# The recurrence's scores later and in one bank, rounded scaled queries later, and wide sums in rounded products

**Profile.** How to read it: one execution, slowest core, us unless ns; L and a number is a source line. 1 busy time by engine, 2 the same in 40 slices (tenths; PEclk the granted TensorE clock), 3 DMA queues, 4 the chain that set the end, 5 groups by cost and what they waited for, 6 DMA issues and landing times.

```text
span 1284.5 us, 16123 instructions
## 1 busy us (share of the span) xinstructions
PE 1272.7 (99%) x6217; PEld 1063.7 (83%) x6217; DVE 751.1 (58%) x1361; ACT 692.7 (54%) x1047; POOL 498.1 (39%) x207
## 2 busy tenths in 40 slices
PE   9999999999999999999999999999999999999998
PEld 7888888888887888888888888888888888888886
DVE  6656556552138356565668388888757556642442
ACT  5535544542235657666447578878655545462422
POOL 4453433434444332322345633343433333234530
PEclk9999999999999999999999999999999999999999
DMA  5732232324333232332143322222223222326411
GB/s 183 268 122 94 90 98 87 98 92 164 96 102 98 76 107 78 97 98 65 58 157 112 115 82 67 81 72 78 83 82 101 84 78 75 96 94 206 163 58 66
DMA packets 42588, 132.30 MB, mean 103 GB/s; under 512 B 6992, under 2 KB 9744, under 8 KB 42000
## 3 DMA queue, kind: packets, MB, share of 16 engines
q1 hardware_dynamic: 36416, 115.36, 28.5%
q10 hardware_dynamic: 6096, 15.92, 3.5%
HBM read 124.97 MB, written 10.49 MB: 105 GB/s over the span
## 4 chain that ended last, share of the span: by engine, by line
PE 83%; DVE 8%; ACT 6%; issue 2%; DMA 1%; POOL 0%; SPq 0%; ACTq 0%; DVEq 0%
PE banks L516 25%; PE banks L518 25%; PE banks L517 25%; PE banks L723 2%; PE banks L715 1%; PE banks L704 1%; ACT whi L1113 1%; DVE hd L2017 1%; DVE ylo L1783 1%; PE banks L630 1%; DMA raw<-w 1%; DVE hs L1984 1%; PE banks L965 1%; DVE nfull L1779 1%; ACT L1403 0%
## 5 line engine op out<-in xcount | busy, mean ns | idle before, releaser
L506 POOL TENSOR_TENSOR wlo<-raw,whi 128x1024 fp32r<-128x1024 f32 (+2 forms) x198 | 487.1, 2462 | 714.4 <-ACT whi L1113 714.2
L516 PE MATMUL banks<-hhi,whi 128*128 128x512 f32 x736 | 293.6, 399 | 0.2 <-DVE hlo L1830 0.2
L518 PE MATMUL banks<-hlo,whi 128*128 128x512 f32 x736 | 287.4, 390 | 0.0
L517 PE MATMUL banks<-hhi,wlo 128*128 128x512 f32 x736 | 287.1, 390 | 0.0
L1113 ACT ACTIVATE whi<-raw 128x1024 fp32r<-128x1024 f32 (+2 forms) x198 | 205.3, 1037 | 144.3 <-PE banks L518 77.7
L516 PE MATMUL banks<-yhi,whi 128*128 128x512 f32 x432 | 170.6, 395 | 0.2 <-DVE ylo L1783 0.2
L518 PE MATMUL banks<-ylo,whi 128*128 128x512 f32 x432 | 168.3, 390 | 0.0
L517 PE MATMUL banks<-yhi,wlo 128*128 128x512 f32 x432 | 168.2, 389 | 0.0
L518 PEld LDWEIGHTS banks<-hlo,whi 128*128 128x128 f32 x736 | 138.2, 188 | 30.0
L516 PEld LDWEIGHTS banks<-hhi,whi 128*128 128x128 f32 x736 | 138.3, 188 | 26.0 <-DVE hlo L1830 1.0
L517 PEld LDWEIGHTS banks<-hhi,wlo 128*128 128x128 f32 x736 | 138.6, 188 | 24.7
(11 more groups left out here) (407 smaller groups left out, 2258.6 us busy)
## 6 DMA issues: line engine op xcount, KB each, us to landing
raw<-w SPq DMA_DIRECT2D x193, 512.0 KB, 3.6
rel_tab<-relx ACTq DMA_DIRECT2D x1, 4096.0 KB, 20.1
tab<-rel_tab SPq DMA_DIRECT2D x16, 224.0 KB, 3.5
x<-xt ACTq DMA_DIRECT2D x1, 2048.0 KB, 9.3
x_kept<-x ACTq DMA_DIRECT2D x1, 2048.0 KB, 7.3
parts_kept<-mcg SPq DMA_DIRECT2D x8, 256.0 KB, 4.4
mgt<-parts_kept SPq DMA_DIRECT2D x8, 256.0 KB, 3.9
x<-x_kept ACTq DMA_DIRECT2D x1, 2048.0 KB, 10.5
```

Of the source, the lines that this page charges most:

```text
L506: nc.gpsimd.tensor_tensor(lo[:, begin:width], raw[:, n % 2, begin:width], f32(hi[:, begin:width]), ALU.subtract).then_inc(lo_done, 1)
L516: nc.tensor.matmul(dst, a[0], b[0], start=first, stop=False)
L517: nc.tensor.matmul(dst, a[1], b[0], start=False, stop=False)
L518: return nc.tensor.matmul(dst, a[0], b[1], start=False, stop=last)
```

**Starting point.**

| what | value |
|---|---|
| time, median of 3 runs | 1286.68 us (1286.53 to 1287.34) |
| the profiled execution | 1286.33 us, span 1284.5 us |
| TensorE (PE) busy | 1272.7 us, 99% of the span |
| VectorE (DVE), ScalarE (ACT), GpSimd (POOL) busy | 751.1, 692.7, 498.1 us |
| granted TensorE clock | 0.999 |
| PE's longest waits in total | 3.2 us in 6 waits, for `hqxlo` (L2056) |
| one head of the recurrence (812 to 840 us) | PE 27.42, DVE 23.90, ACT 22.02, POOL 10.89 of 28.00 us |
| the chain that ended last, by engine | PE 83%, DVE 8%, ACT 6% |
| that chain from 772 to 836 us, in the recurrence | only pieces of ACT, DVE and issue |
| TensorE's gap from one product's start to the next | 0.23 us at 512 columns, 0.15 us at 320 |

**Computes.**

```python
def hgrn2_recurrence(q, k, v, log_f):        # chunks of 32 tokens
    ...
    b = jnp.cumsum(log_f, axis=3)
    q_in = q * jnp.exp(b)
    k_in = k * jnp.exp(-b)
    k_out = k * jnp.exp(b_last - b)
    scores = jnp.einsum('nbhtk,nbhsk->nbhts', q_in, k_in)
    scores = jnp.where(causal, scores, 0.0)
    o_intra = jnp.einsum('nbhts,nbhsv->nbhtv', scores, v)

    def step(state, inp):
        q_n, k_n, v_n, dec_n = inp
        o_inter = jnp.einsum('bhtk,bhkv->bhtv', q_n, state)
        state = state * dec_n[..., None] + jnp.einsum('bhsk,bhsv->bhkv', k_n, v_n)
        return state, o_inter
    ...

def rms_norm_2(x, g):
    xf = x.astype(jnp.float32)
    y = xf * lax.rsqrt(jnp.mean(xf * xf, axis=-1, keepdims=True) + EPS)
    return (y * g.astype(jnp.float32)).astype(x.dtype)
```

**Modification.** The fourth score block (t = 3), which was made in two column groups in free columns of two banks, becomes one group of 320 columns in bank 3, where the first outputs also stand. The first score products move from step 5 to step 6, and blocks 0, 3 and 2 all come in step 7; the third state update, which goes to bank 3, now waits for the masking of the scores (`far1`). On VectorE the scaled queries `hqb` are made after the output sum of the head before, and no longer ahead of the low halves. On ScalarE their rounding (`hg_scaled`) moves from the end of `hg_halves` into the next round, behind `hg_low` and a `cut()`, ahead of the silu. The five wide sums of ones with diagonal blocks become two rounded products each, of the high and the low half of the factors. (The same edits in the other norms, and the names of the steps, are left out here.)

```diff
@@ -800,36 +808,31 @@
                     last = nc.tensor.transpose(bank[4][:, t * P:(t + 1) * P], hkb[:, t, :], ident)
                 last.then_inc(htP.did("kt"), 1)
 
-            def hg_block(s, t, cols=slice(0, P + CROSS)):
+            def hg_block(s, t):
                 keys = [u[:, t * P:(t + 1) * P] for u in hkos]
-                of, to = 5 * S + t * S, slice(HC + cols.start, HC + cols.stop)
-                if t == TT - 1:
-                    of = (5 * S if cols.start == 0 else 6 * S - CROSS) + CROSS + P
-                return mm3(banks[:, of + cols.start:of + cols.stop], keys, [u[:, t, to] for u in hqxs], True, True)
+                return mm3(bank[(5, 6, 7, 3)[t]][:, 0:CROSS + P], keys, [u[:, t, HC:] for u in hqxs], True, True)
 
             def hg_square(u):
                 pe.wait_ge(hoV.sem, hoV.at("sqlo", u))
                 if u < HH - 1:
                     pe.wait_ge(htA.sem, htA.at("z", u + 1))
-                nc.tensor.matmul(sum_bank(u), hones[:, :], hsqhi[:, :], start=True, stop=False)
-                nc.tensor.matmul(sum_bank(u), hones[:, :], hsqlo[:, :], start=False, stop=True).then_inc(hoP.did("ms"), 1)
+                nc.tensor.matmul(sum_bank(u), wones[:, :], hsqhi[:, :], start=True, stop=False)
+                nc.tensor.matmul(sum_bank(u), wones[:, :], hsqlo[:, :], start=False, stop=True).then_inc(hoP.did("ms"), 1)
 
             def hg_scores(r, k):
                 s, u = r - 1, r - 2
                 if k == 3:
                     hg_keys(s)
-                if k == 5:
+                if k == 6:
                     pe.wait_ge(hpV.sem, hpV.at("qlo", s))
                     if s >= 1:
                         pe.wait_ge(htV.sem, htV.at("far1", s - 1))
                     hg_block(s, 1)
-                    hg_block(s, 3, slice(CROSS, CROSS + P))
-                if k == 6:
+                if k == 7:
                     if s >= 1:
                         pe.wait_ge(hoV.sem, hoV.at("sum", s - 1))
                     hg_block(s, 0)
-                if k == 7:
-                    hg_block(s, 3, slice(0, CROSS))
+                    hg_block(s, 3)
                     if s >= 1:
                         pe.wait_ge(mzA.sem, mzA.at("z", s - 1))
                     hg_block(s, 2).then_inc(htP.did("scores"), 1)
...
@@ -842,6 +845,8 @@
                 if k == 3:
                     pe.wait_ge(htV.sem, htV.at("ktlo", s))
                 t = k - 3
+                if t == TT - 2:
+                    pe.wait_ge(htV.sem, htV.at("far1", s))
                 values = hv[s // TT][:, s % TT, t, :, :]
                 nc.tensor.matmul(update_pairs[t], hkts[0][:, t, :], values, start=True, stop=False)
                 last = nc.tensor.matmul(update_pairs[t][:, 0:P], hkts[1][:, t, :], values[:, 0, :], start=False, stop=True)
...
@@ -999,13 +1004,20 @@
 
             pe.wait_ge(mzA.sem, mzA.all())
             slab("g0", 0, bank[7], h)
-            pe.wait_ge(dnV.sem, dnV.at("diag"))
-            nc.tensor.matmul(bank[3], ones, ddiag[:, 0, :], start=True, stop=True)
-            pe.wait_ge(dnV.sem, dnV.at("sum"))
-            nc.tensor.matmul(bank[5], ones, ddiag[:, 1, :], start=True, stop=True).then_inc(dnP.did("wide"), 1)
+            pe.wait_ge(dnV.sem, dnV.at("diaglo"))
+            nc.tensor.matmul(bank[3], wones[:, :], lhi[:, QL, :], start=True, stop=False)
+            nc.tensor.matmul(bank[3], wones[:, :], llo[:, QL, :], start=False, stop=True).then_inc(dnP.did("wide0"), 1)
+
+            def second_wide(k):
+                if k == 1:
+                    pe.wait_ge(dnV.sem, dnV.at("cross3"))
+                    nc.tensor.matmul(bank[5], wones[:, :], lhi[:, QL + 1, :], start=True, stop=False)
+                    nc.tensor.matmul(bank[5], wones[:, :], llo[:, QL + 1, :], start=False,
+                                     stop=True).then_inc(dnP.did("wide1"), 1)
+
             pe.wait_ge(mcA.sem, mcA.at("gate", 0))
             pe.wait_ge(hoV.sem, hoV.all())
-            slab("pa", 0, bank[7], head_out)
+            slab("pa", 0, bank[7], head_out, between=second_wide)
             for r in range(MH):
                 ml_project(r)
                 if r >= 1:
...
@@ -1425,6 +1446,8 @@
                 nc.scalar.activation(hkos[0][:, :], hd[:, :], ACT.Copy).then_inc(hpA.did("kohi"), 1)
                 act.wait_ge(hpV.sem, hpV.at("three", r))
                 nc.scalar.activation(hqxs[0][:, :, HC:HX], hqx[:, :, HC:], ACT.Copy).then_inc(hpA.did("qhi"), 1)
+
+            def hg_scaled(r):
                 act.wait_ge(hpV.sem, hpV.at("qb", r))
                 nc.scalar.activation(hqbs[:, r % 2, :, 0, :], hqb[:, :, :], ACT.Copy).then_inc(hpA.did("qbhi"), 1)
 
...
@@ -1433,7 +1456,10 @@
                 s, u = r - 1, r - 2
                 if u >= 0:
                     hg_low(u)
-                cut()
+                    cut()
+                    hg_scaled(s)
+                else:
+                    cut()
                 if s >= 0:
                     hg_silu_z(s)
                 if r >= 2:
...
@@ -1665,8 +1693,24 @@
             V.tensor_scalar(lbn[:, :], lb[:, 2, :], 1.0, -1.0, ALU.mult, ALU.add).then_inc(proV.did("minus"), 1)
             dve.wait_ge(proA.sem, proA.at("tok"))
             dve.wait_ge(ld_cst, 16)
-            V.tensor_tensor(r0[:, 1, :].rearrange("p (t n) -> p t n", n=P), ident.unsqueeze(1).to_broadcast([P, TT, P]),
-                            rtok[:, 2, :].unsqueeze(2).to_broadcast([P, TT, P]), ALU.mult).then_inc(proV.did("diag"), 1)
+            V.tensor_copy(wones[:, :], ones).then_inc(proV.did("wones"), 1)
+
+            def diagonal(to, factor):
+                n = factor.shape[1]
+                return V.tensor_tensor(to.rearrange("p (t n) -> p t n", n=P), ident.unsqueeze(1).to_broadcast([P, n, P]),
+                                       factor.unsqueeze(2).to_broadcast([P, n, P]), ALU.mult)
+
+            def split_diagonal(done, factor, hi, lo=None):
+                n = factor.shape[1]
+                V.tensor_copy(fhi[:, 0:n], factor).then_inc(done.did("rhi"), 1)
+                dve.wait_ge(done.sem, done.at("rhi"))
+                V.tensor_tensor(flo[:, 0:n], factor, f32(fhi[:, 0:n]), ALU.subtract).then_inc(done.did("rlo"), 1)
+                diagonal(hi, f32(fhi[:, 0:n])).then_inc(done.did("diag"), 1)
+                if lo is not None:
+                    dve.wait_ge(done.sem, done.at("rlo"))
+                    diagonal(lo, flo[:, 0:n]).then_inc(done.did("diaglo"), 1)
+
+            split_diagonal(proV, rtok[:, 2, :], hhi[:, KT - 1, :], hlo[:, KT - 1, :])
 
             def stats_of(r):
                 for t in range(TT):
...
@@ -1971,13 +2013,12 @@
                 dve.wait_ge(htP.sem, htP.at("scores", s))
                 hs3, mask = blocks(hs[:, :]), hm[:, S:S + P + CROSS].bitcast(U32).unsqueeze(1)
                 first = banks[:, 5 * S:8 * S].rearrange("p (b n) -> p b n", n=S)
-                cross, diag_last = bank[5][:, CROSS + P:S].unsqueeze(1), bank[6][:, CROSS + P:CROSS + 2 * P].unsqueeze(1)
+                final = bank[3].unsqueeze(1)
                 before = None
                 for name, c, at in (("diag", 0, CROSS), ("near", 1, 0), ("mid", 2, 3 * HC), ("far", 3, 5 * HC)):
                     n = P - c * HC
                     of = 0 if name == "diag" else P + at
-                    last = diag_last if name == "diag" else cross[:, :, at:at + n]
-                    for g, got in enumerate((first[:, :, at:at + n], last)):
+                    for g, got in enumerate((first[:, :, at:at + n], final[:, :, at:at + n])):
                         rows = (slice(0, TT - 1), slice(TT - 1, TT))[g]
                         if before:
                             dve.wait_ge(htV.sem, htV.at(f"{before}{g}", s))
...
@@ -2044,9 +2085,6 @@
                 V.tensor_tensor(hkb[:, :, :].rearrange("p b (c i) -> p b c i", i=HC), chunks(hd[:, :])[:, 0:TT - 1],
                                 spread(hfac[:, 0:TT - 1, 8:12].unsqueeze(3), (TT - 1, HB, HC)),
                                 ALU.mult).then_inc(hpV.did("kb"), 1)
-                V.tensor_tensor(hqb[:, :, :].rearrange("p b (c i) -> p b c i", i=HC), qin[:, 1:TT],
-                                spread(hfac[:, 1:TT, 0:4].unsqueeze(3), (TT - 1, HB, HC)),
-                                ALU.mult).then_inc(hpV.did("qb"), 1)
                 dve.wait_ge(hpA.sem, hpA.at("qehi", r))
                 V.tensor_tensor(hqxs[1][:, :, HX:], blocks(hen[:, :]), f32(hqxs[0][:, :, HX:]),
                                 ALU.subtract).then_inc(hpV.did("qelo"), 1)
...
@@ -2057,6 +2095,9 @@
                                 ALU.subtract).then_inc(hpV.did("qlo"), 1)
                 if r >= 1:
                     hg_sum(r - 1)
+                V.tensor_tensor(hqb[:, :, :].rearrange("p b (c i) -> p b c i", i=HC), qin[:, 1:TT],
+                                spread(hfac[:, 1:TT, 0:4].unsqueeze(3), (TT - 1, HB, HC)),
+                                ALU.mult).then_inc(hpV.did("qb"), 1)
```

(79 more changed lines are left out.)

**After the run.** Run time went up by 1.6%.

The changed kernel takes 1307.42 us (median of 5 runs, 1305.3 to 1307.66) for 1286.68 us before: 20.7 us more. The ratio is 1.0156, with a 95% interval from 1.0141 to 1.0171. The profiled execution took 1307.57 us, with a span of 1305.8 us and a mean granted TensorE clock of 0.990 for 0.999.

What follows compares the result with a forecast made beforehand. The loop of ScalarE and VectorE was taken to bound the recurrence: six heads at 2.9 us and one at 2.2 give 19.6 us; less 2 us for the sums and some slack, 16 us remain: 1302.5 us, between 1288 and 1307.

Steps and rivals of the forecast that it cites:

- The direction: Whole kernel: slower, at 1302.5 us; chances: faster 0.15, same 0.03, slower 0.82.
- the loop of ScalarE and VectorE, not TensorE, sets the rhythm: Recurrence: the ScalarE and VectorE loop closes in 28.0 us; from 772 to 836 us the chain of waits has only their pieces.
- the gains that the prediction gave TensorE in the recurrence: Recurrence: the 0.58 us wait goes (3.2 us over six heads); the fourth block as one group saves 0.2 us a head.
- main sum: Whole kernel: six heads at 2.9 us and one at 2.2 give 19.6 us, less 2 us and some slack: 16 us slower.
- strongest case for a faster kernel: Whole kernel: hidden slack makes the delayed rounding free; only TensorE's gains count, 3.2, 1.6 and 2 us: about 1279 us; faster 0.15.
- GpSimd's subtraction holds up VectorE's operation: Recurrence: subtraction lasts until about 803.7 us, scaled queries ready at 804.1, table load at 804.7 for 801.77, 2.9 us later.
- The prediction's other case: Recurrence: only the new order counts, GpSimd does not hold VectorE up; 1.1 us more a head, about 1291 us; no chance given.
- The recurrence: Seven heads of the ScalarE and VectorE loop: six lose 2.9 us and one 2.2 us, 19.6 us in all.
- The slack that was taken off at both ends: Both ends: some slack, taken off the 19.6 us loss along with 2 us for the sums, leaving 16 us.
- The wide sums: Five float32 sums on TensorE: each took about 0.9 us, two rounded products take 0.47; 2 us less in all.

**Why the prediction came out as it did.**

The direction was forecast, with 1302.5 us and a range up to 1307 us; 1307.42 us measured lies 0.4 us above that end. The mechanism of the loss held; two terms of the sum were mis-sized, and the lower clock of TensorE was in none of them.

**The main cause** is the new place of the scaled queries on VectorE. They are now made behind the output sum of the head before, while GpSimd subtracts a weight slab, and ScalarE must round them before it loads the table for the silu that frees the bank of TensorE's last score block. With VectorE's operation alone put back, the kernel took 1283.8 us for 1307.4 us. With the new order alone in the kernel before, it took 1307.05 us for 1286.7 us. So the order makes the whole loss, and of the order it is VectorE's half that costs: ScalarE rounded just as late in the kernel of 1283.8 us.

**That the loop of ScalarE and VectorE, not TensorE, sets the rhythm** was right. TensorE was 98% busy in that stage before (27.42 of 28.00 us), yet a head lasted as long as the relay of the other two. With VectorE's and ScalarE's work on the scaled queries both in the old place and all the savings of TensorE kept, a head still takes 28.0 us and the kernel 1284.97 us. This is also why the gains that the prediction gave TensorE in the recurrence, 0.58 us and 0.2 us a head, did not shorten the rounds: its wait moved from the low half of the queries to the keys (1.8 us in five waits). Only the stretch from the seventh to the eighth silu took 0.6 us less. The prediction rightly left these gains out of its main sum. Its strongest case for a faster kernel rested on them: 3.2, 1.6 and 2 us make 6.8 us, so 1279.9 us where it says about 1279, and with the old order the edits gained 1.8 us of that.

**That GpSimd's subtraction holds up VectorE's operation** was right in size too. The scaled queries were forecast to be ready 0.4 us behind the subtraction, and they were (0.42 us); the table load was forecast 2.9 us later, and a head became 2.8 us longer. With the weight cast moved behind the rounding, the same operation took 0.55 us for 2.15 us. Of the 2.8 us, then, 1.6 us are GpSimd's hold, and the rest, 1.2 us, is that the queries come behind the low halves and the output sum. The prediction's other case, in which GpSimd does not hold VectorE up (1.1 us a head, about 1291 us), named that rest and fell by the 1.6 us. The Trainium skill says the same of the hold in "SBUF — State Buffer", section "Who interferes with whom": a VectorE instruction with two SBUF inputs contends with a GpSimd instruction that reads SBUF, and whichever issues second is blocked until the first is done. By that rule the trace agrees on both sides: the scaled queries, with both operands in SBUF, took 2.15 us, and the output sum, with one operand in PSUM, took 0.75 us for its two pieces with and without GpSimd at work.

**The recurrence was mis-sized**: 19.6 us less some slack were forecast, and 21.7 us came. The slack that was taken off at both ends, 1.6 us, was not there: up to the first silu the recurrence lost 2.6 us, where 2.2 had been forecast for one of the heads. And the lower clock was not in the sum; it makes about 2.2 us of the difference. In one head TensorE ran at 1.2 GHz for some 6.8 us behind a wait of 3.1 us, and set the pace: the head took 31.99 us, 1.2 us over the regular 30.8. Behind the last wait it ran at 1.2 GHz for 3.4 us, which cost it about 1.6 us; the whole kernel fell 1.0 us further behind between the seventh and the eighth silu. In the other heads the loop of ScalarE and VectorE hid the lower clock. The Trainium skill, "TensorE: Matmul & The Clock Gate", section "HAM oscillation — how this bites in real kernels", tells of a loop whose waits let the clock fall, so that each next tile starts slow. The trace agrees in the head with the wait of 3.1 us, where the granted clock was 0.50 when work began again. Behind the other six waits, of 2.0 to 2.15 us, it was 1.00 at that moment; behind the first of them it did not fall at all, and behind the others it fell to 0.50 only 1.1 to 1.5 us later.

**The wide sums were mis-sized**: 2 us less were forecast. By the marks in the traces 1.3 us were lost before the recurrence and 1.5 us won behind it, so 0.2 us came, as far as these stretches hold the sums' effect alone. TensorE's own part of one did shrink: from the start of the sum of the shared norm to the start of the third product behind it took 1.33 us before (380.43 to 381.76) and 0.95 us after (380.58 to 381.53), 0.38 us and not the 0.4 to 0.5 us forecast. But around the shared norm the changed kernel lost 0.8 us net (from 0.2 us late at 377 us to 1.0 late at 431). TensorE's waits there for the low halves of the normalised tiles grew from 0.2 to 0.8 us. The factors are now split and made into two diagonals before the sum can start, so that the tiles behind it come later; that this extra work on the two engines is the reason was not tested by itself.

**What to carry to other kernels.**

Before work is moved within an engine's order, ask what stands behind it on the next engine: the operation that was held up by GpSimd for free became the head of a relay through a rounding, a table load and two silus, and 1.6 us of hold and 1.2 us of later place were paid in each of seven heads. An engine that is 98% busy need not be the one that sets the rhythm: if the distance between the same record in two rounds is made up of other engines' records without a gap, savings on the busy engine show up only as another wait. Of two operations of VectorE that could fall under a GpSimd operation, let it be the one whose result is needed last, or one that reads PSUM. The relay of both kernels holds another such meeting: the difference of the summed decays on VectorE (`hd`, L2017 before, 128x512 elements) took 2.71 us in every head, where another subtraction or product of this size took 0.69 us. At 793.13 us before, it started 1.2 us into a subtraction of GpSimd and ended 0.55 us behind it. That about 2 us a head could be won there is an estimate from these rows; no run moved it.

**What the runs showed of the hardware that was not expected.**

Waits of nearly one length left the clock of TensorE at different levels. The changed kernel waited seven times for the silu. Behind the first wait, of 2.0 us, the granted clock stayed at 1.00. In the second, of 3.1 us, it fell about 0.6 us before work began again, and stayed at 0.50 for some 6.8 us. In the others, of 2.0 to 2.15 us, it stayed at 1.00 (so from 934 to 938 us) and fell 1.1 to 1.5 us after work had begun again, for 3.4 us of full work. Waits of 0.6 us a head, before, had no such effect. In the kernel with the new order alone, the three waits of 2.5 us each ended with the clock at 0.50, and three of the four of 1.7 to 2.1 us had no fall behind them. So the cost of such waits changes from head to head. The times spread by 2.4 and 3.7 us in these two kernels, for 0.9 us in the kernel before, which would fit this; one execution of each was profiled, so it isn't shown.

GpSimd is slowed as well when the two meet: the same subtraction of 1024 elements took 2.36 us with nothing of VectorE beside it, 2.82 us where it started while VectorE's low half of the queries still ran, and 3.36 us at 830.60 us of the changed kernel, where a scan of VectorE had started at 830.54 us.
